# Recurrence stage: the last chunk's y transposition and the next keys' sum of squares issued ahead of the first level's products

## The chip, the cores and the metric

The kernel runs on one core of a Trainium2 chip. The metric is the device time of one execution in microseconds (us); smaller is better. Engines are called by their names in the profile: PE is TensorE, DVE is VectorE, ACT is ScalarE, POOL is GpSimd, SP issues DMAs.

## The reference, cut to what matters

Two encoder layers run one after the other on 512 tokens of width 1024. The second one mixes time with a bidirectional RWKV-7 scan, and the change lies in that scan alone:

```python
kk = heads(k * k_k)
kk = kk / jnp.maximum(jnp.sqrt(jnp.sum(kk * kk, axis=-1, keepdims=True)), 1e-12)   # sum of the keys' squares
...
def step(state, inp):
    r_t, w_t, k_t, v_t, a_t, b_t = inp
    sa = jnp.einsum('bhvk,bhk->bhv', state, a_t)
    state = state * w_t[:, :, None, :] + sa[..., None] * b_t[:, :, None, :] + v_t[..., None] * k_t[:, :, None, :]
    return state, jnp.einsum('bhvk,bhk->bhv', state, r_t)
...
y = ys[0] + ys[1]                                                                  # forward and backward
mu = jnp.mean(y, axis=-1, keepdims=True)
var = jnp.mean(jnp.square(y - mu), axis=-1, keepdims=True)
yn = ((y - mu) * lax.rsqrt(var + GN_EPS)).reshape(B_, S_, D_) * ln_g.astype(f32) + ln_b.astype(f32)
```

## The kernel before, in words

The stage `rwkv_mix` works through 8 chunks, c = 0 to 7, of 128 of the 1024 channels (two heads of 64), each over all 512 tokens, cut in `TC` = 4 blocks of 128. z = 0 is the forward scan, z = 1 the backward one; "side" is the half of a double-buffered tile. Chunk 0 and chunk 7 are written out; chunks 1 to 6 are the two bodies of a hardware loop with three rounds (`over_chunks`), so chunks 1, 3, 5 run one body and chunks 2, 4, 6 the other. Each engine has its own program, its instructions run in the order written, and engines meet at semaphores alone (`wait_ge`).

One chunk on PE, in program order:

1. Five transpositions to token-major tiles (L2507), copied by ACT.
2. Twelve groups of masked products, `products` (L2490), kinds 0, 1, 2 for z = 0 and then for z = 1, two heads each. DVE copies each group out of its PSUM bank into `MT` through a mask (`COPY_PREDICATED`, L2289) and counts it in `prod_out`. DVE does six of these copies, then `rescale` of the last chunk's y (L2264, L2266, into `rm_y`), then the other six. Copies 11 and 12 are those that free banks 2 and 3.
3. Inversion of the triangular matrices in levels 4, 5 and 6. The 16 x 16 blocks on the diagonal are inverted by POOL from data that SP relays through memory, and come back as `rm_T<-inverses` (L2051, semaphore `blocks_loaded`). On each level `double_p` multiplies NT by T into the P bank (L2520, `rm_T,x`) and transposes T (L2538), for z = 0 and z = 1; ACT copies both out (L2436, L2439); `double_q` multiplies these (L2520, `rm_P,x`), and DVE puts the result into T (L2308).
4. `transposed_products` of the next chunk, from which the relay for the next chunk starts, and then the recurrence over four blocks.

`transpose_y(c - 1)` (L2480, 4 instructions) writes bank 2 (`Y_BANK`), from `rm_y`; ACT's `affine` (L2414) reads it, after its copies of level 4. `sum_kk(c + 1)` (L2470, 1 instruction) writes bank 3 (`KK_BANK`), from `rm_sq` (ACT, L2382, of `rm_kk` by DVE, L2192); DVE's L2220 reads it. Both banks are free once `prod_out` has reached `made + 12`. The waits of the first level's products are fewer:

```python
pe.wait_ge(prod_out, made + 5 + z)
pe.wait_ge(blocks_loaded, LANDED * c + LANDED)
...
pe.wait_ge(prod_out, made + 7 + h)      # ahead of the transpositions of T for z = 0
```

Of the kernel before, what the change touches and what calls it, by code (L numbers as in the profile page):

```python
# [1796 lines left out]
def rwkv_mix(K, proj, wo_early):  # L1797
# [22 lines left out]
    with ExitStack() as ctx:  # L1820
# [117 lines left out]
        def pair(lv, z):  # L1938

            return 2 * (lv - FIRST_LEVEL) + z + 1  # L1940

        def turn(lv, z, h):
            return 4 * (lv - FIRST_LEVEL) + 2 * z + h + 1

        def changed(m, z, lv):

            return m.rearrange("p u (k two w) -> p u k two w", two=2, w=1 << lv)[:, :, :, z, :]
# [57 lines left out]
        with nc.Block() as block:  # L2005
# [461 lines left out]
            def _(pe):  # L2467
                def sum_kk(c):
                    pe.wait_ge(kx_squared, c + 1)
                    nc.tensor.matmul(K.ps[KK_BANK][:, :], K.const("ones_sum"), sq[:, :], start=True, stop=True).then_inc(kk_summed, 1)  # L2470

                def sum_bonus(c, side):
                    pe.wait_ge(bonus_ready, c + 1)
                    nc.tensor.matmul(K.ps[Y_BANK][:, :], K.const("ones_sum"), bonus[:, side], start=True,
                                     stop=True).then_inc(bonus_summed, 1)

                def transpose_y(c):
                    pe.wait_ge(yn_ready, c + 1)
                    for b in range(TC):
                        last = nc.tensor.transpose(K.ps[Y_BANK][:, b * P:(b + 1) * P], y[:, b, :], K.const("ident"))  # L2480
                    last.then_inc(yt_done, 1)
# [18 lines left out]
                def body(c, side, first, last_chunk):  # L2500
# [17 lines left out]
                    def eight(z, out, left, right, sem_):  # L2518
                        for u in range(8):
                            last = nc.tensor.matmul(out(u), left(u), right(u), start=True, stop=True)  # L2520
                        last.then_inc(sem_, 1)

                    def double_p(lv, z):
                        if lv > FIRST_LEVEL:
                            pe.wait_ge(inv_out, PER * c + pair(lv - 1, z))
                            pe.wait_ge(p_out, PER * c + pair(lv - 1, z))
                        else:
                            pe.wait_ge(prod_out, made + 5 + z)
                            pe.wait_ge(blocks_loaded, LANDED * c + LANDED)
                        eight(z, lambda u: K.ps[P_BANK + z][:, u * HD:(u + 1) * HD], lambda u: NT[:, 2 * z + u // 4, u % 4, :],  # L2530
                              lambda u: changed(Tm[:, 2 * z + u // 4, u % 4:u % 4 + 1, :], z, lv)[:, 0], p_done)
                        for h in range(2):
                            if turn(lv, z, h) > 2:
                                pe.wait_ge(tt_out, TURNS * c + turn(lv, z, h) - 2)
                            else:
                                pe.wait_ge(prod_out, made + 7 + h)
                            for u in range(4):
                                last = nc.tensor.transpose(K.ps[T_BANK + h][:, u * P:(u + 1) * P], Tm[:, 2 * z + h, u, :],  # L2538
                                                           K.const("ident"))
                            last.then_inc(tt_done, 1)  # L2540

                    def double_q(lv, z):
                        pe.wait_ge(p_out, PER * c + pair(lv, z))
                        pe.wait_ge(tt_out, TURNS * c + turn(lv, z, 1))
                        if lv == FIRST_LEVEL:
                            pe.wait_ge(prod_out, made + 9 + z)
                        t_of = lambda u: TT[:, 2 * z + u // 4, u % 4, :]
                        p_of = lambda u: Pb[:, z, u, :]
                        if lv < NLEV:
                            eight(z, lambda u: K.ps[Q_BANK + z][:, u * HD:(u + 1) * HD], t_of, p_of, q_done)  # L2550
                        else:
                            eight(z, lambda u: K.ps[Q_BANK + z][HEADS[z], u * HD:(u + 1) * HD], p_of,
                                  lambda u: t_of(u)[:, HEADS[1 - z]], q_done)

                    for lv in range(FIRST_LEVEL, NLEV + 1):
                        double_p(lv, 0)
                        double_p(lv, 1)
                        if lv == FIRST_LEVEL:
                            pe.wait_ge(prod_out, made + 12)
                            if not first:  # L2560
                                transpose_y(c - 1)
                            if not last_chunk:
                                sum_kk(c + 1)
                        double_q(lv, 0)
                        double_q(lv, 1)
                        if not last_chunk and lv == FIRST_LEVEL + 1:
                            if not first:
                                pe.wait_ge(ln_ready, c)
                            sum_bonus(c + 1, 1 - side)
# [72 lines left out]
                for z in range(2):  # L2642
                    pe.wait_ge(nt_out[z], 2)
                pe.wait_ge(proj.evacuated, len(proj.outs))
                over_chunks(pe, body)
                transpose_y(DC - 1)
    return infront
# [103 lines left out]
```

## Time and profile before

| | |
|---|---|
| median of 3 runs | 4424.95 us (4422.11 to 4428.83) |
| profiled execution, its own time | 4424.48 us |
| its span | 4422.7 us, mean granted PE clock 0.978 |
| PE busy | 4247.9 us, 96% of the span |
| DVE busy / ACT busy | 2354.2 us / 1444.8 us |
| this stage's recurrence, 2253.1 to 2780.0 us | 526.90 us, PE busy 483.22, DVE 325.07, ACT 207.87; granted clock 0.94 |

Times in the rows are counted from the span's start. The time of an execution is 1.8 us above its span; changes are added to the time. The granted clock of PE is given as a share of full speed: 1.00 is 2.4 GHz, 0.50 is 1.2 GHz, and a number between them means that a stretch had both.

### The profile page before, as it was taken

The page shows a single profiled execution, that of the slowest core. Times are in us where ns is not written, and L with a number is a line of the kernel's source. Part 1 is how long each engine was busy: PE and PEld are TensorE (multiplying, and loading weights), DVE is VectorE, ACT ScalarE, POOL GpSimd, SP SyncE. Part 2 cuts the span into 40 slices and gives each one's busy share as a digit, 9 for nine tenths or more (in the row PEclk, how much of TensorE's full clock was granted, in tenths as well). Part 3 has the DMA queues.
Part 4 walks back from the last instruction along what each step waited for, and adds up shares of the span by engine and source line. Part 5 has one row for each costly group of instructions (what it writes and reads, how often), then busy time and mean ns, then how long its engine had stood idle before and what let it go on. Part 6 is the DMA issues. An engine that isn't in the chain of part 4 may idle for free. (4 is left out here: it accounts for less than half of the span.)

```text
span 4422.7 us, 60489 instructions
## 1 busy us (share of the span) xinstructions
PE 4247.9 (96%) x22436; PEld 3437.5 (78%) x22436; DVE 2354.2 (53%) x3959; ACT 1444.8 (33%) x1977; POOL 460.5 (10%) x389
## 2 busy tenths in 40 slices
PE   6998999999999999998989999799999999999999
PEld 3454888888888888885778889588888888888887
DVE  5763794555234555556356664489455523444444
ACT  2251333333222222223434433333333322222222
POOL 0000341000000000001331231234100000000000
PEclk9998999999999999998989999899999999999999
DMA  6401245556656666644511110224566565555653
GB/s 254 147 1 60 88 140 178 190 207 209 201 169 240 222 240 221 229 169 153 178 52 48 33 44 25 100 85 143 175 210 205 190 212 181 182 199 180 199 185 133
DMA packets 289722, 694.18 MB, mean 157 GB/s; under 512 B 48248, under 2 KB 116344, under 8 KB 281504
## 3 DMA queue, kind: packets, MB, share of 16 engines
q1 hardware_dynamic: 287264, 675.32, 45.0%
q0 software_dynamic: 2304, 16.78, 1.0%
q8 instruction: 100, 1.64, 0.2%
q14 instruction: 54, 0.44, 0.0%
HBM read 534.72 MB, written 157.32 MB: 156 GB/s over the span
## 5 line engine op out<-in xcount | busy, mean ns | idle before, releaser
L1362 DVE TENSOR_TENSOR pe_lo<-pe_raw,pe_hi 128x2048 fp32r<-128x2048 f32 x222 | 508.9, 2292 | 1271.0 <-ACT pe_hi L1131 1271.0
L821 PE MATMUL bank<-pe_hh,pe_hi 128*128 128x512 f32 x2304 | 913.8, 397 | 37.9 <-POOL pe_lo L1235 37.7
L823 PE MATMUL bank<-pe_hh,pe_lo 128*128 128x512 f32 x2304 | 899.6, 390 | 0.0
L822 PE MATMUL bank<-pe_hl,pe_hi 128*128 128x512 f32 x2304 | 899.3, 390 | 0.0
L822 PE MATMUL bank<-pe_al,pe_hi 128*128 128x512 f32 x2048 | 797.2, 389 | 0.0
L821 PE MATMUL bank<-pe_ah,pe_hi 128*128 128x512 f32 x2048 | 797.2, 389 | 0.0
L823 PE MATMUL bank<-pe_ah,pe_lo 128*128 128x512 f32 x2048 | 797.1, 389 | 0.0
L1131 ACT ACTIVATE pe_hi<-pe_raw 128x2048 fp32r<-128x2048 f32 x272 | 520.4, 1913 | 586.7 <-PE bank L823 580.9
L821 PEld LDWEIGHTS bank<-pe_hh,pe_hi 128*128 128x128 f32 x2304 | 433.6, 188 | 127.5 <-POOL pe_lo L1235 39.7
L823 PEld LDWEIGHTS bank<-pe_hh,pe_lo 128*128 128x128 f32 x2304 | 433.1, 188 | 91.1
L822 PEld LDWEIGHTS bank<-pe_hl,pe_hi 128*128 128x128 f32 x2304 | 434.0, 188 | 85.2
L1148 ACT ACTIVATE h<-bank 128x512 f32<-128x512 f32 x256 | 153.4, 599 | 979.2 <-PE bank L823 822.5
L823 PEld LDWEIGHTS bank<-pe_ah,pe_lo 128*128 128x128 f32 x2048 | 384.5, 188 | 79.8
L821 PEld LDWEIGHTS bank<-pe_ah,pe_hi 128*128 128x128 f32 x2048 | 384.5, 188 | 79.7
L822 PEld LDWEIGHTS bank<-pe_al,pe_hi 128*128 128x128 f32 x2048 | 384.5, 188 | 79.7
L1235 POOL TENSOR_TENSOR pe_lo<-pe_raw,pe_hi 128x2048 fp32r<-128x2048 f32 x50 | 237.7, 4754 | 590.1 <-ACT pe_hi L1131 590.1
L1207 ACT ACTIVATE pe_ah<-h 128x512 fp32r<-128x512 f32 x256 | 150.4, 627 | 396.0 <-DVE h L1396 396.0
L1665 POOL TENSOR_TENSOR rp_wl<-rp_wt,rp_wh 128x1024 fp32r<-128x1024 f32 x24 | 59.5, 2479 | 1451.7 <-ACT rp_wh L1754 1451.7
L1404 DVE TENSOR_TENSOR pe_al<-h,pe_ah 128x512 fp32r<-128x512 f32 x256 | 165.6, 688 | 28.7 <-ACT pe_ah L1207 25.5
L1396 DVE TENSOR_TENSOR h<-h,pe_w 128x512 f32<-128x512 f32 x256 | 164.6, 685 | 0.0
L1178 ACT ACTIVATE pe_shared<-bank 128x512 f32<-128x512 f32 x256 | 137.8, 595 | 0.0
L456 PE MATMUL bank<-h,at_wt 128*128 128x512 f32 x288 | 128.3, 598 | 8.7 <-DMA at_wt<-in_w_in 8.7
(311 smaller groups left out, 5026.5 us busy)
## 6 DMA issues: line engine op xcount, KB each, us to landing
pe_raw<-in_stream SPq DMA_DIRECT2D x272, 1024.0 KB, 5.6
acts<-h SPq DMA_DIRECT2D x128, 512.0 KB, 6.8
gates<-pe_shared SPq DMA_DIRECT2D x32, 2048.0 KB, 7.4
pe_w<-gates SPq DMA_DIRECT2D x32, 2048.0 KB, 10.3
h<-acts SPq DMA_DIRECT2D x128, 512.0 KB, 4.1
ada_ring<-in_ada_w SPq DMA_DIRECT2D x32, 768.0 KB, 6.9
at_ada_ring<-in_ada_w POOLq DMA_DIRECT2D x16, 1024.0 KB, 7.5
rwkv_proj<-rp_out SPq DMA_DIRECT2D x64, 256.0 KB, 2.2
```

Of the source, the lines that this page charges most:

```text
L456: last = nc.tensor.matmul(K.ps[m % 3][:, :], wt[:, m % WR, k, :], K.hc(k), start=(k == 0), stop=(k == DC - 1))
L821: nc.tensor.matmul(out, left[0], right[0], start=start, stop=False)
L822: nc.tensor.matmul(out, left[0], right[1], start=False, stop=False)
L823: return nc.tensor.matmul(out, left[1], right[0], start=False, stop=stop)
L1131: nc.scalar.activation(hi[:, side], raw[:, side], ACT.Copy).then_inc(high, 1)
L1148: nc.scalar.activation(K.hc(2 * side + r), K.ps[2 * side + r][:, :], ACT.Gelu_apprx_tanh).then_inc(evacuated, 1)
L1178: nc.scalar.activation(stage[:, e // 4, :, at:at + G], K.ps[4 + QS * slot + q][:, :].rearrange("p (t n) -> p n t", t=G), ACT.Copy, scale=1 ...
L1207: nc.scalar.activation(ah[:, side, r, :], K.hc(4 + 2 * side + r), ACT.Copy).then_inc(a_high, 1)
L1235: nc.gpsimd.tensor_tensor(lo[:, side], raw[:, side], hi[:, side].bitcast(F32), ALU.subtract).then_inc(low, 1)
L1362: nc.vector.tensor_tensor(lo[:, side], raw[:, side], hi[:, side].bitcast(F32), ALU.subtract).then_inc(low, 1)
L1396: nc.vector.tensor_tensor(raw_a, raw_a, w[:, slot, :, 2 * e % W_BLOCKS + r, :], ALU.mult).then_inc(gated, 1)
L1404: nc.vector.tensor_tensor(al[:, side, r, :], K.hc(4 + 2 * side + r), ah[:, side, r, :].bitcast(F32), ALU.subtract).then_inc(a_low, 1)
```

## The change

On the first level the wait for `made + 12` and the two pieces of work behind it, the transposition of the last chunk's y and the sum of the next keys' squares, are written ahead of both `double_p` instead of behind them. Only PE's program changes; DVE, ACT, POOL and SP have the same instructions in the same order.

```diff
                     for lv in range(FIRST_LEVEL, NLEV + 1):
-                        double_p(lv, 0)
-                        double_p(lv, 1)
                         if lv == FIRST_LEVEL:
                             pe.wait_ge(prod_out, made + 12)
                             if not first:
                                 transpose_y(c - 1)
                             if not last_chunk:
                                 sum_kk(c + 1)
+                        double_p(lv, 0)
+                        double_p(lv, 1)
                         double_q(lv, 0)
                         double_q(lv, 1)
```

On PE in chunk 0, between the masked products (L2490) and the first level's `double_q` (L2520 with `rm_P`), which has no y of a chunk before it:

```order
 L2490 MATMUL bank<-rm_R,rm_B 128x128 x8
 L2490 MATMUL bank<-rm_R,rm_C 128x128 x8
+L2470 MATMUL bank<-rm_sq,consts 128x512
 L2520 MATMUL bank<-rm_T,x 128x64 x8
 L2538 MATMUL bank<-consts,rm_T 128x128 x8
 L2520 MATMUL bank<-rm_T,x 128x64 x8
 L2538 MATMUL bank<-consts,rm_T 128x128 x8
-L2470 MATMUL bank<-rm_sq,consts 128x512
```

The sum of squares moved up past both products and both transpositions of T.

On PE in the loop's two bodies (chunks 1 to 6), the place behind the last masked product, where the work is now (the register rows carry the waits on counts that depend on the round; L2528 and L2529 are those of `double_p`):

```order
 L2489 REGISTER_ALU
 L2490 MATMUL bank<-rm_R,rm_C 128x128 x7
+L2557 REGISTER_ALU
+L2480 MATMUL bank<-consts,rm_y 128x128 x4
+L2469 REGISTER_ALU
+L2470 MATMUL bank<-rm_sq,consts 128x512
 L2528 REGISTER_ALU
```

The wait, the four transpositions of y and the sum stand directly behind the masked products.

The same bodies at the end of the first level's `double_p`, where the work was:

```order
 L2520 MATMUL bank<-rm_T,x 128x64 x8
 L2538 MATMUL bank<-consts,rm_T 128x128 x8
-L2559 REGISTER_ALU
-L2480 MATMUL bank<-consts,rm_y 128x128 x4
-L2469 REGISTER_ALU
-L2470 MATMUL bank<-rm_sq,consts 128x512
 L2543 ISA
```

There the first `double_q` (L2543 and behind) now follows the second `double_p` directly. In chunk 7 the transposition of y moves in the same way, and there is no sum.

## Rows read from the trace of the kernel before

**Rows 1.** Who waited for whom, whole recurrence: us in total, times, longest.

```profile
PE bank L2520 <- DMA rm_T<-inverses: 14.3, 5, 4.5
```

**Rows 2.** Timeline of chunk 1: start us, us, engine, line, instruction.

```profile
2321.86 1.50 PE L2490 MATMUL bank<-rm_R,rm_C 64*128 64x128 f32 x15
2326.53 2.46 PE L2520 MATMUL bank<-rm_T,x 128*128 128x64 f32 x16 [3.17 <-DMA rm_T<-inverses]
...
2333.49 0.60 PE L2480 MATMUL bank<-consts,rm_y 128*128 128x128 f32 x4
2333.93 1.02 PE L2470 MATMUL bank<-rm_sq,consts 128*128 128x512 f32 x2
2334.79 3.68 PE L2520 MATMUL bank<-rm_P,x 128*128 128x64 f32 x32
```

**Rows 3.** Timeline of chunk 1, DVE: its last six masked copies.

```profile
2324.57 3.74 DVE L2289 COPY_PREDICATED rm_MT<-rm_tri,bank 128x512 f32<-128x512 uint32 x6
```

**Rows 4.** Timeline of chunks 2 and 6: last masked copies and first product.

```profile
2388.93 3.74 DVE L2289 COPY_PREDICATED rm_MT<-rm_tri,bank 128x512 f32<-128x512 uint32 x6
2390.88 3.67 PE L2520 MATMUL bank<-rm_T,x 128*128 128x64 f32 x16 [3.23 <-DMA rm_T<-inverses]
...
2649.41 3.72 DVE L2289 COPY_PREDICATED rm_MT<-rm_tri,bank 128x512 f32<-128x512 uint32 x6
2652.69 3.68 PE L2520 MATMUL bank<-rm_T,x 128*128 128x64 f32 x16 [4.54 <-DMA rm_T<-inverses]
```

**Rows 5.** Timeline of chunks 3 and 7: the same two rows.

```profile
2458.80 2.00 PE L2520 MATMUL bank<-rm_T,x 128*128 128x64 f32 x16
2459.30 3.81 DVE L2289 COPY_PREDICATED rm_MT<-rm_tri,bank 128x512 f32<-128x512 uint32 x6
...
2715.42 1.97 PE L2520 MATMUL bank<-rm_T,x 128*128 128x64 f32 x16 [0.17 <-DMA rm_T<-inverses]
2715.99 3.80 DVE L2289 COPY_PREDICATED rm_MT<-rm_tri,bank 128x512 f32<-128x512 uint32 x6
```

**Rows 6.** Timeline of chunk 0.

```profile
2253.04 7.34 DVE L2289 COPY_PREDICATED rm_MT<-rm_tri,bank 128x512 f32<-128x512 uint32 x12
2258.06 3.67 PE L2520 MATMUL bank<-rm_T,x 128*128 128x64 f32 x16
2260.28 0.45 DVE L2192 TENSOR_SCALAR rm_kk<-rm_infront,cols 128x512 f32<-128x512 f32 x1
2260.77 0.63 ACT L2382 ACTIVATE rm_sq<-rm_kk 128x512 f32<-128x512 f32 x1 [26.38 <-DVE rm_kk L2192]
```

**Rows 7.** Timeline: a DVE copy and the PE instruction that waits for it.

```profile
2741.06 0.69 DVE L2311 COPY x<-bank 64x512 f32<-64x512 f32 x1 [0.24 <-PE bank L2520]
2741.81 0.49 PE L2605 MATMUL bank<-rm_S,rm_A 128*128 128x128 f32 x2 [0.90 <-DVE x L2311]
```

**Rows 8.** Busy time by stretch: us, busy by engine (instructions), granted clock, DMA share, GB/s.

```profile
core 0: us, PE busy (x) PEld busy (x) DVE busy (x) ACT busy (x) POOL busy (x), PEclk, DMA share, GB/s
2253.76:2273.43 19.67, 19.67 (x114) 18.35 (x115) 15.34 (x21) 7.66 (x11) 2.51 (x1) 0.59 0.06 21
2326.53:2334.79 8.26, 8.26 (x55) 7.78 (x55) 1.78 (x3) 3.77 (x7) 0.00 (x0) 0.79 0.01 2
2390.88:2400.02 9.14, 9.14 (x55) 8.66 (x56) 1.79 (x3) 3.78 (x7) 0.00 (x0) 0.71 0.01 2
2458.80:2465.43 6.63, 6.63 (x57) 6.15 (x56) 4.31 (x7) 3.56 (x7) 0.03 (x1) 1.00 0.01 2
2652.69:2662.32 9.63, 9.63 (x55) 9.15 (x56) 0.44 (x1) 3.78 (x7) 0.00 (x0) 0.67 0.01 2
2715.42:2721.16 5.74, 5.74 (x53) 5.74 (x54) 4.36 (x7) 2.69 (x6) 0.00 (x0) 1.00 0.66 251
```

**Rows 9.** Timeline of chunk 1, level 5 (PE, ACT) and ACT's wait ahead of it.

```profile
2335.72 0.63 ACT L2394 ACTIVATE rm_norm<-rm_norm 128x512 f32<-128x512 f32 x1 [0.65 <-DVE rm_norm L2220]
...
2341.23 1.08 ACT L2439 ACTIVATE x<-bank 128x512 f32<-128x512 f32 x2
...
2342.71 1.04 PE L2538 MATMUL bank<-consts,rm_T 128*128 128x128 f32 x8
2343.59 3.68 PE L2520 MATMUL bank<-rm_P,x 128*128 128x64 f32 x32
```

## The prediction

> **What bounds the kernel now.** I read the page first: PE is busy 96% of the span, and the recurrence holds 43.7 of its idle microseconds (526.90 less 483.22, in the table). So a microsecond on PE's path in that stage should be a microsecond of the time. I then read the list of waits of the stage. The wait that matters at the edited place is that of the first level's first product for the inverted diagonal blocks, 14.3 us over five chunks [rows 1]. Then I read the timeline of every chunk around that product, on PE and DVE together, because the edit puts another wait (12 masked copies) and two pieces of work in front of it. Three things are to be seen.
>
> First, the work moved is short and directly on PE's path. In chunk 1 the transposition of y starts at 2333.49, the sum at 2333.93 and `double_q` at 2334.79, with no gap: 1.30 us together, 0.44 for y and 0.86 for the sum [rows 2].
>
> Second, there is an idle stretch into which it seems to fit. In chunk 1 PE sits idle 3.17 us for the DMA before 2326.53 [rows 2], in chunk 2 3.23, in chunk 6 4.54 [rows 4]; chunk 4 repeats chunk 2 with 3.15. In chunk 7 the wait is 0.17 and in chunk 3 there is none [rows 5]; chunk 5 repeats chunk 3. In chunk 0 there is none either.
>
> Third, and this decides it, the twelfth masked copy is later than the landing everywhere. In chunk 1 DVE's last six copies end at 2324.57 + 3.74 = 2328.31, which is 1.78 us after the first product has begun [rows 2, 3]. PE's wait at the old place never cost anything, since `double_p` takes five and more microseconds. At the new place it stands in front of everything.
>
> **The change part by part.** Nothing is added or removed but places; PE issues the same instructions. I split each chunk at two times: W, the end of the wait behind the masked products, and Q, the start of `double_q`. Between W and Q lies the same set of work before and after (y, sum, both `double_p`), only in another order. So the shift of Q is the shift of W plus the change of what the clock costs between the two.
>
> *The shift of W.* The new W is the end of the twelfth copy plus the time of a semaphore; a DVE copy that ends at 2741.75 releases PE at 2741.81, so 0.06, and I take 0.1 [rows 7]. The y that is transposed is written by DVE before its last six copies, so it costs no wait of its own; the squares are ready as well, except in chunk 0.
> - Chunk 1: 2328.31 + 0.1 - 2326.53 = 1.88 [rows 2, 3].
> - Chunk 2: 2392.67 + 0.1 - 2390.88 = 1.89 [rows 4]. Chunk 4 is the same pattern, 1.96.
> - Chunk 6: 2653.13 + 0.1 - 2652.69 = 0.54 [rows 4].
> - Chunk 3: 2463.11 + 0.1 - 2458.80 = 4.41 [rows 5]. Chunk 5 is the same pattern, 4.48.
> - Chunk 7: 2719.79 + 0.1 - 2715.42 = 4.47 [rows 5].
> - Chunk 0: the twelfth copy ends at 2260.38, but the sum needs the squares. DVE makes the keys after its copies, ACT squares them until 2261.40, so 2261.40 + 0.1 - 2258.06 = 3.44 [rows 6].
>
> The sum is 1.88 + 1.89 + 1.96 + 0.54 + 4.41 + 4.48 + 4.47 + 3.44 = 23.1 us.
>
> *What is queued behind the wait, and who waits for it.* Behind it on PE stand both `double_p`, so ACT's copies of P and of the transposed T, `double_q`, DVE's copies into T, the two further levels, the next chunk's `transposed_products`, and with them the relay of the diagonal blocks. All of that is later by the shift; so is the landing for the next chunk, which is measured from `transposed_products`. The masked copies of the next chunk shift by the same amount, since PE's products precede them. The eight shifts therefore add up, and none is given back by a longer or shorter DMA wait. After the change the DMA wait should not be seen at all: the landing is earlier than the copies.
>
> *What the early sum gives.* DVE gets its sum and ACT its square root (0.65 us waited for in chunk 1) sooner [rows 9]. The saving of 1.30 us behind `double_p` is real only if ACT keeps up: on level 5 its copies of the transposed T end at 2342.31, the first of them about 0.54 earlier, at 2341.8, and PE needs that one at 2342.71, 0.9 later [rows 9]. PE comes 1.30 earlier and ACT 0.65, which leaves some 0.25. I take 0; below zero it would cost a few tenths in each of seven chunks, 2 us in all.
>
> *The clock.* Rows show that each long wait ahead of the first product is followed by a stretch at 1.2 GHz. The same work from W to Q takes 6.63 us in chunk 3, granted clock 1.00, behind no wait; 8.26 in chunk 1 (0.79, wait 3.17); 9.14 in chunk 2 (0.71, wait 3.23); 9.63 in chunk 6 (0.67, wait 4.54) [rows 4, 8, 2]. The clock so costs 1.63, 2.51 and 3.00 there, 1.64 in chunk 4, 8.8 us together; in chunk 7, which took 5.74 at 1.00 [rows 8], and in 3 and 5 it costs nothing. After the change chunks 1 to 7 each wait 4.3 to 5.1 us. Bounds: the half clock might pass entirely during the longer waits and cost nothing (-8.8), or cost as much as in chunk 6 in all seven chunks (7 x 3.00 - 8.8 = +12.2). By length of wait all seven are nearest to chunk 6, but how much of the slow stretch falls on work differs from chunk to chunk for similar waits (1.63 and 2.51), so I take a little less, 2.7 each: 18.9 - 8.8 = +10.1. Chunk 0 runs at mean 0.59 until 2273.43 already [rows 8]; its wait may end the slow stretch sooner or later by half of 3.44, 1.7 either way, and I take 0.
>
> The Trainium skill, in "TensorE: Matmul & The Clock Gate", section "HAM oscillation — how this bites in real kernels", says that a kernel which makes TensorE wait before every group of matmuls begins each group with a throttled clock and pays for the warming each time. The trace agrees in four chunks (0.79, 0.71, 0.67 behind waits; 1.00 behind none). By that rule chunks 3, 5 and 7 become slow starters too, as in the sum; without it the sum would be 23.1 alone.
>
> **Sum.** 4424.48 + 23.1 + 10.1 = 4457.7; the profiled execution lies 0.5 below the median, so I predict 4457.5 us.
>
> **Rivals.**
> - *The wait decides, the clock does not get worse* (a slow stretch passes in the wait itself). For it: in chunk 1 only part of the work behind a 3.17 us wait was slow. Against: chunk 6. Time 4424.5 + 23.1 + (0 to -8.8) = 4438.8 to 4447.6. Chance 0.14.
> - *The work fits into the DMA wait*: y and sum run while the blocks are on the way, and PE saves 1.30 us in each of chunks 1, 2, 4, 6, and nothing elsewhere: 4424.5 - 5.2 = 4419.3, faster than before, at least 4410.5 if it also spared all 8.8 us of the clock. It decides from the point where the twelfth copy ends 1.3 us ahead of the landing; the rows have it 1.78 us behind at chunk 1 and 0.44 behind at best [rows 2 to 4]. Only if DVE's copies, which go through the last masked products without pause, ran ahead of the trace would it come. Chance 0.03.
> - *The wait is absorbed*: the path from W does not set the stage's end, because DVE or the relay is later anyway, or the change does nothing. For it: DVE and ACT are close behind PE on level 5. Against: the relay starts from PE's products, and DVE's and ACT's work on each level waits for PE's. Time 4424.5 within 8.8. Chance 0.03.
> - *More is lost*: ACT becomes late on level 5 (2 us), chunk 0's clock stays low longer (1.7), all starts cost 3.00 (2.1): 4457.5 + 5.8 = 4463.3. Chance 0.15.
>
> **How the numbers follow.** The forecast, with 4450 to 4461 as its own range, has 0.65. A measurement of this kernel tells 0.2%, 8.8 us, from no change. The range from 4444 to 4463.5 takes in the forecast, the better half of the first rival and most of the last. Slower is the forecast, the first rival and the last, 0.94; same 0.03; faster 0.03.
>
> **What would show each step.** In the profile of the changed kernel PE's wait before the first level should be for DVE's masked copies (L2289) in chunks 1 to 7, standing in front of the transposition of y (L2480), about 5 us in chunks 1, 2, 4, 6 and 4.3 to 4.5 in chunks 3, 5, 7; in chunk 0 in front of L2470, some 3.2 us, for ACT's square. The wait for `rm_T<-inverses` should be gone. `double_q` should follow the last transposition of T with no gap. The stretch from W to Q should show a granted clock near 0.7 in chunks 3, 5 and 7, which had 1.00. The recurrence should last 33 us longer, and everything outside should last the same. The prediction is wrong if the masked copies end before the landing, if the recurrence grows by much more than the waits and the clock explain, or if chunks 3, 5 and 7 keep 1.00 (then about 4449).

## The result and the profile after

| | before | after |
|---|---|---|
| median | 4426.59 us (4422.11 to 4428.83, 4 runs) | 4457.15 us (4454.46 to 4457.77, 4 runs) |
| ratio, 95% interval | | 1.0073 [1.0060, 1.0085] |
| span of the profiled execution | 4422.7 us | 4456.0 us |
| recurrence, first masked copy to the next stage's first product | 2253.04 to 2776.80 = 523.76 us | 2251.86 to 2810.26 = 558.40 us |

The change makes the kernel slower by 0.73%, 30.6 us between the medians and 33.3 us between the profiled executions. The recurrence alone holds 34.6 us of it; the rest of the program takes 1.3 us less, which is small beside what executions of one kernel differ by. Three executions in the runs below (5578.79 us of "DVE's copies early", 6186.06 and 8695.22 us of the kernel before) stand far above all others and are left out of medians and ratios.

In the list of waits of the recurrence (us in total, times, longest) the entry for the DMA of the diagonal blocks [rows 1] is gone. In its place stand:

```profile
PE bank L2480 <- DVE rm_MT L2289: 34.4, 7, 5.1
PE bank L2470 <- ACT rm_sq L2382: 3.4, 1, 3.4
```

The seven waits are those of chunks 1 to 7, in front of the transposition of y. 14.3 us of waiting has become 37.8. The timeline of chunk 1, which answers to [rows 2, 3]:

```profile
2324.49 3.72 DVE L2289 COPY_PREDICATED rm_MT<-rm_tri,bank 128x512 f32<-128x512 uint32 x6
...
2321.78 1.49 PE L2490 MATMUL bank<-rm_R,rm_C 64*128 64x128 f32 x15
2328.27 1.12 PE L2480 MATMUL bank<-consts,rm_y 128*128 128x128 f32 x4 [4.99 <-DVE rm_MT L2289]
2329.18 1.92 PE L2470 MATMUL bank<-rm_sq,consts 128*128 128x512 f32 x2
2330.89 2.46 PE L2520 MATMUL bank<-rm_T,x 128*128 128x64 f32 x16
2333.18 1.04 PE L2538 MATMUL bank<-consts,rm_T 128*128 128x128 f32 x8
2334.06 1.90 PE L2520 MATMUL bank<-rm_T,x 128*128 128x64 f32 x16
2335.80 1.05 PE L2538 MATMUL bank<-consts,rm_T 128*128 128x128 f32 x8
2336.68 3.68 PE L2520 MATMUL bank<-rm_P,x 128*128 128x64 f32 x32
```

The reader is to see three things. The copies end at 2324.49 + 3.72 = 2328.21 and PE starts at 2328.27: the twelfth copy ends the wait. The sum now runs at the slow clock (1.71 us from its start to the first product; 0.86 in [rows 2]). And the first product starts at 2330.89 behind the sum, with no wait for the blocks left in front of it. In chunk 3, which had no wait at all [rows 5]:

```profile
2464.61 3.72 DVE L2289 COPY_PREDICATED rm_MT<-rm_tri,bank 128x512 f32<-128x512 uint32 x6
...
2468.39 0.97 PE L2480 MATMUL bank<-consts,rm_y 128*128 128x128 f32 x4 [4.75 <-DVE rm_MT L2289]
```

and in chunk 0 [rows 6]:

```profile
2260.36 2.03 PE L2470 MATMUL bank<-rm_sq,consts 128*128 128x512 f32 x2 [3.40 <-ACT rm_sq L2382]
```

The stretches from W to Q of chunks 0 to 7 (columns as in [rows 8]):

```profile
2260.36:2269.82 9.46, 9.46 (x50) 8.43 (x51) 6.76 (x8) 3.46 (x6) 2.51 (x1) 0.64 0.00 0
2328.27:2336.68 8.41, 8.41 (x54) 7.38 (x55) 0.69 (x1) 2.26 (x5) 0.00 (x0) 0.77 0.01 2
2394.66:2405.60 10.94, 10.94 (x55) 9.91 (x55) 0.69 (x1) 2.48 (x5) 0.00 (x0) 0.58 0.01 1
2468.39:2476.64 8.25, 8.25 (x55) 7.21 (x55) 0.69 (x1) 2.26 (x5) 0.00 (x0) 0.79 0.01 2
2534.48:2545.48 11.00, 11.00 (x54) 9.96 (x55) 0.69 (x1) 2.47 (x5) 0.00 (x0) 0.58 0.01 1
2608.86:2616.94 8.08, 8.08 (x54) 7.05 (x55) 0.69 (x1) 2.26 (x5) 0.00 (x0) 0.81 0.01 2
2674.62:2685.52 10.90, 10.90 (x54) 9.86 (x55) 0.69 (x1) 2.47 (x5) 0.00 (x0) 0.59 0.01 2
2743.06:2753.99 10.93, 10.93 (x53) 10.93 (x53) 0.00 (x0) 2.99 (x5) 0.00 (x0) 0.50 0.10 38
```

The mean granted clock from W to Q is now between 0.50 and 0.81 in every chunk. The table gives the loss by chunk, from these starts and ends and those of before. The first column is how much later W comes, counted from the Q of the chunk before (in chunk 0 from the first masked copy); the second is how much longer the stretch from W to Q became:

| chunk | W, predicted | W, measured | W to Q, predicted | W to Q, measured |
|---|---|---|---|---|
| 0 | 3.44 | 3.48 | 0 | -2.40 |
| 1 | 1.88 | 1.84 | 1.1 | 0.15 |
| 2 | 1.89 | 1.89 | 0.2 | 1.80 |
| 3 | 4.41 | 4.01 | 2.7 | 1.62 |
| 4 | 1.96 | 1.82 | 1.1 | 2.73 |
| 5 | 4.48 | 4.50 | 2.7 | 1.46 |
| 6 | 0.54 | 0.21 | -0.3 | 1.27 |
| 7 | 4.47 | 4.44 | 2.7 | 5.19 |
| sum | 23.1 | 22.2 | 10.1 | 11.8 |

The 34.0 us of the measured columns and 0.6 behind the last Q (2721.16 to 2776.80 before, 2753.99 to 2810.26 after) are the recurrence's 34.6.

### The profile page after: what moved, and what is told of

It is laid out like the page before. It is cut to its first block and busy times, and to the rows that moved or that the text cites. A ratio compares the mean times of both kernels' runs of the same rounds, so it can differ in the third digit from the quotient of the medians.

```text
span 4456.0 us, 60489 instructions
## 1 busy us (share of the span) xinstructions
PE 4260.0 (96%) x22436; PEld 3447.6 (77%) x22436; DVE 2355.0 (53%) x3959; ACT 1444.8 (32%) x1977; POOL 460.2 (10%) x389
## 5 line engine op out<-in xcount | busy, mean ns | idle before, releaser
L821 PE MATMUL bank<-pe_hh,pe_hi 128*128 128x512 f32 x2304 | 914.2, 397 | 37.8 <-POOL pe_lo L1235 37.7
```

The source lines that it names most:

```text
L821: nc.tensor.matmul(out, left[0], right[0], start=start, stop=False)
```

## The experiments

All edits are to the changed kernel or to the one before, as said; ratios are to the kernel before. The runs were made on three chips, each beside its own executions of the kernel before, so the ratios compare better than the medians do. In the first four, y and sum mean `transpose_y(c - 1)` and `sum_kk(c + 1)`.

**The wait alone.** In the kernel before, only the wait is moved.

```diff
+                        if lv == FIRST_LEVEL:
+                            pe.wait_ge(prod_out, made + 12)
                         double_p(lv, 0)
                         double_p(lv, 1)
                         if lv == FIRST_LEVEL:
-                            pe.wait_ge(prod_out, made + 12)
                             if not first:
                                 transpose_y(c - 1)
```

> Only the wait for the twelfth masked copy is moved ahead of the first level's products; the transposition of y and the sum stay at their old place. Theory (the wait costs, not the order of the work): the same shift of the wait's end in chunks 1 to 7, y and sum again between the products and double_q, so about the changed kernel's time, 4455 to 4458 us; chunk 0 waits for the copy alone and not for the squares, 1 us less. Rival (the two pieces of work cost where they now stand): close to the kernel before, 4425 to 4430.

Measured: 4455.33 us, ratio 1.0062 [1.0049, 1.0076]. In its list of waits:

```profile
PE bank L2520 <- DVE rm_MT L2289: 36.1, 8, 5.2
```

and in the timeline of its chunk 1:

```profile
2329.87 3.67 PE L2520 MATMUL bank<-rm_T,x 128*128 128x64 f32 x16 [5.16 <-DVE rm_MT L2289]
```

The wait alone, with every piece of work at its old place, makes up nearly the whole loss (29 us between medians, 22 to 34 by the interval, of 31). Within that interval, the order of the work is not what costs. The profiled execution was the slowest of the five, 4466.58 us; its stretches from W to Q in chunks 1 to 7 add up to 76.2 us, where those of the changed kernel add up to 68.5.

**Between the two `double_p`.** Against the kernel before:

```diff
                         double_p(lv, 0)
-                        double_p(lv, 1)
                         if lv == FIRST_LEVEL:
                             pe.wait_ge(prod_out, made + 12)
                             ...
+                        double_p(lv, 1)
```

> Wait, transposition of y and sum stand between the first level's double_p for z = 0 and that for z = 1. Theory: PE comes to the wait 2.7 us or more after the first product's start. In chunks 1, 2, 4 and 6 the twelfth copy is there by then (1.8, 1.8, 1.9 and 0.4 us after that start in the kernel before), in chunks 3, 5 and 7 (4.3 to 4.4 us) PE still waits 1.7 us: 5 us more than before, 4430 to 4433. Rival (ahead of any double_p work the two pieces are harmful, by order): near the changed kernel, 4450 or more.

Measured: 4430.01 us, ratio 1.0005 [0.9996, 1.0014]. The wait has cover again from the first `double_p`. In the list of waits that for the DMA is back, and of those for the copies at this place a little is left:

```profile
PE bank L2520 <- DMA rm_T<-inverses: 17.2, 6, 4.9
...
PE bank L2480 <- DVE rm_MT L2289: 2.4, 2, 1.2
```

The list has two waits of 2.4 us together where three of 1.7 were expected. The interval (2 us less to 6 us more) takes in the expected 5 us as well as nothing, so the experiment excludes the rival but does not measure the remainder. That y and sum stand ahead of a `double_p` costs next to nothing once the wait is covered.

**Chunk 7 alone.** In the kernel before, a flag `early` puts the block ahead of the products, else it stays behind them: `early = lv == FIRST_LEVEL and last_chunk`.

> The change in chunk 7 alone. Theory: wait's end 4.4 us later, and as there is then a wait of 4.5 us, a half-clock stretch on top, 5.2 us in the changed kernel's trace: 4432 to 4437. Rival (no clock cost, only the wait): 4431. Rival (the loss of a chunk is absorbed later): 4426 to 4428.

Measured: 4433.58 us, ratio 1.0012 [1.0002, 1.0021]. Its trace has a wait of 4.52 us in chunk 7 and a stretch of 8.98 us at 0.62, where [rows 8] has 5.74 at 1.00:

```profile
2712.38:2721.36 8.98, 8.98 (x52) 8.98 (x53) 0.00 (x0) 2.47 (x5) 0.00 (x0) 0.62 0.04 16
```

So in this trace one chunk that used to start at full clock pays 4.5 us for the wait (W counted from the Q of chunk 6: 57.63 us, 53.10 before) and 3.2 more for the clock. That the loss reaches the end rests on the median alone, with an interval of 1 to 9 us: the execution that was profiled was the fastest of the eleven (4424.96, the slowest took 4440.59), helped by stretches of only 8.3 us in chunks 1, 2, 4 and 6. The interval does not tell the expected 6 to 11 us from the rival without a clock cost (5).

**Chunks 2, 4 and 6 alone.** The same with `early = lv == FIRST_LEVEL and side == 0 and not first`.

> The change in chunks 2, 4 and 6 alone, those where a wait for the DMA stands ahead of the first product. Theory (shifts add up): the wait's ends later by 1.9, 1.8 and 0.2 to 0.5, clock cost higher by 1.3 to 2.7 in each: 8 to 10 us more, 4434 to 4437. Rival (the work fills a wait that is there anyway, so no loss where there is one): 4420 to 4427.

Measured: 4430.06 us, ratio 1.0009 [1.0000, 1.0018], 0 to 8 us. Where PE had a DMA wait of 3 us or more to fill, the move shows no gain. The list of waits has those for the copies, three of about 5 us:

```profile
PE bank L2480 <- DVE rm_MT L2289: 15.2, 3, 5.1
```

and the stretches from W to Q of chunks 2, 4 and 6 are:

```profile
2392.59:2400.49 7.90, 7.90 (x55) 6.87 (x56) 0.69 (x1) 2.26 (x5) 0.00 (x0) 0.83 0.01 2
2523.16:2533.91 10.75, 10.74 (x54) 9.71 (x55) 0.69 (x1) 2.46 (x5) 0.00 (x0) 0.60 0.01 2
2656.65:2667.22 10.57, 10.57 (x54) 9.54 (x55) 0.69 (x1) 2.47 (x5) 0.00 (x0) 0.61 0.01 2
```

I expected 8 to 10 us and got 4 at the medians. The stretches add up to 29.2 us, those of [rows 8] and of chunk 4 to 27.0, so the clock added 2.2 here and not the 5.8 of the changed kernel's trace. The W shifts (1.83, 1.92 and 0.08, counted as above) came as expected. The expectation failed in the clock term. That term differs from execution to execution: chunk 1, whose code is untouched here, took 11.54 us from its first product to Q in this trace and 8.26 in that of the kernel before.

**The changed kernel with a busy PE in the waits.** To the changed kernel, products of constants whose results are overwritten:

```diff
+                    if not first:
+                        pe.wait_ge(prod_out, made + 5)
+                        for _ in range(20):
+                            nc.tensor.matmul(K.ps[P_BANK][:, 0:P], K.const("ones_sum"), K.const("cos")[:, 0:P],
+                                             start=True, stop=True)
                     for lv in range(FIRST_LEVEL, NLEV + 1):
                         if lv == FIRST_LEVEL:
                             pe.wait_ge(prod_out, made + 12)
```

> The changed kernel, with 20 small products of constants (128x128, 0.22 us each at the full clock, 4.4 us) that PE issues into the free P bank while it waits for the twelfth copy, in chunks 1 to 7; their results are overwritten. Theory (the half clock is the second part of the loss): the waits' ends stay, the stretch from the wait to double_q falls to 6.63 us (5.74 in chunk 7) from 8.1 to 11.0, 23 us in all: 4434 to 4440. Rival (the stretch is long for another reason, such as ACT or the order): 4455 or more.

Measured: 4433.70 us, ratio 1.0019 [1.0010, 1.0028]; 23.4 us less than the changed kernel. Its stretches from W to Q, chunks 1, 2, 3 and 7, against those of after:

```profile
2328.46:2334.98 6.52, 6.52 (x57) 6.04 (x55) 0.69 (x1) 2.25 (x5) 0.00 (x0) 1.00 0.00 0
2392.63:2399.20 6.57, 6.57 (x54) 6.09 (x55) 0.69 (x1) 2.25 (x5) 0.00 (x0) 1.00 0.00 0
2463.80:2470.38 6.58, 6.58 (x57) 6.10 (x55) 0.69 (x1) 2.26 (x5) 0.00 (x0) 1.00 0.00 0
2726.09:2731.80 5.71, 5.71 (x53) 5.71 (x53) 0.00 (x0) 2.25 (x5) 0.00 (x0) 1.00 0.01 4
```

The same work takes 5.7 to 6.6 us at 1.00; chunks 1 to 7 together take 45.1 us for the 68.5 of the changed kernel, which is the 23.4 us of the medians. y begins no sooner and the work is the same, so this is the clock (in chunk 1 of this trace the filling even ran on to 2328.62, past the end of the copies at 2327.38, and y began 1.1 us late). So 23 us is the clock's share of the changed kernel in chunks 1 to 7, of which the kernel before paid 8.8 in its trace too. In "TensorE: Matmul & The Clock Gate", section "HAM oscillation — how this bites in real kernels", the Trainium skill advises, for thin matmuls, an order of the loop that does all of a tile's products before it waits for a DMA, so that TensorE keeps its full clock. Products that compute nothing keep the clock at 1.00 in the seven stretches here.

**The same, in chunks 2, 4, 6 or in chunks 1, 3, 5, 7.** Again to the changed kernel; the condition of the filling is `side == 0 and not first`, or `side == 1`.

> The changed kernel, with the 20 small products of constants in the wait of chunks 2, 4 and 6 alone. Theory: the stretch from the wait to double_q falls there from 10.9 to 6.6 us, 13 us in all, and stays at 8 to 11 in the other chunks: 4443 to 4446. Rival (only the odd chunks' and the last one's starts, fast before, carry the clock's share): 4453 or more.

> The changed kernel, with the 20 small products in the wait of chunks 1, 3, 5 and 7 alone. Theory: 1.8 + 1.6 + 1.5 + 5.2 us less, 10 in all: 4446 to 4449; together with the run before about the 23 us that filling all seven waits gave. Rival (the half clock of one chunk hangs on what the other chunks do): the two savings do not add up to 23.

Measured: 4446.52 us, 1.0047 [1.0033, 1.0061], and 4442.60 us, 1.0037 [1.0023, 1.0052]. That is 10.6 and 14.6 less than the changed kernel, 25.2 together, against 23.4 for all seven. The savings add up within what these medians can tell; the first came a little short of what was expected (13), the second beyond it (10). In the traces the filled chunks did what was expected of them, 6.5 to 6.6 us each (5.7 in chunk 7). What differed were the chunks left alone. With the even ones filled, chunks 1, 3, 5 and 7 took 8.55, 8.75, 10.76 and 10.93 us, 3.3 more than in the changed kernel's trace; with the odd ones filled, chunks 2, 4 and 6 took 8.62, 10.47 and 8.54, 5.2 less. Whether the filling of other chunks does that, or only chance from one execution to the next, one profile of each cannot tell.

**The kernel before with a busy PE in its DMA waits.** 13 such products ahead of the first level, in chunks 2, 4 and 6 of the kernel before.

> The kernel before, with 13 such small products (2.9 us at the full clock) in the wait for the DMA in chunks 2, 4 and 6. Theory: these chunks' clock cost of 2.5, 1.6 and 3.0 us goes away: 4417 to 4422. Rival (the clock cost is not due to the wait): 4425 to 4430.

Measured: 4417.35 us, ratio 0.9979 [0.9970, 0.9988], 8 us faster. The timeline of its chunk 2, which waits for the DMA as before, yet starts and stays at the full clock:

```profile
2389.68 3.17 PE L2558 MATMUL bank<-consts 128*128 128x128 f32 x26
2394.35 2.00 PE L2520 MATMUL bank<-rm_T,x 128*128 128x64 f32 x16 [1.50 <-DMA rm_T<-inverses]
```

The stretches from the first product to Q in chunks 2 and 6:

```profile
2394.35:2400.97 6.62, 6.62 (x54) 6.15 (x55) 0.43 (x1) 3.55 (x7) 0.00 (x0) 1.00 0.01 2
2651.48:2659.74 8.26, 8.26 (x55) 7.78 (x56) 0.16 (x1) 3.77 (x7) 0.00 (x0) 0.79 0.01 2
```

In chunk 6 the filling ended 1.77 us before the first product and the clock still fell; in chunk 2, with a gap of 1.50, it did not. The profiled execution was the slowest of the eleven (4422.25 us).

**DVE's copies early.** To the kernel before, in chunks 2, 4 and 6: DVE centres and rescales the last y behind all twelve copies.

```diff
-                    if not first:
+                    late = side == 0 and not first
+                    if not first and not late:
                         center(c - 1)
 ...
-                        if z == 0 and not first:
+                        if z == 0 and not first and not late:
                             rescale(c - 1)
+                    if late:
+                        center(c - 1)
+                        rescale(c - 1)
```

ACT's `deviation(c - 1)` moves behind `scale_keys` under the same condition.

> The kernel before, where in chunks 2, 4 and 6 DVE does the centring and rescaling of the last y behind its twelve masked copies and not ahead of and between them (ACT's square root moved to match). Theory: copies end 4 us sooner, before the landing, but nothing on the path waits for them, so 4424 to 4429. Y is ready some 4 us before its transposition.

Measured: 4427.29 us, ratio 1.0006 [0.9998, 1.0015]. As expected, nothing on the path waited for those copies. But earlier copies free the banks of the masked products earlier, so PE is through with those sooner (5.6 us from first to last in chunk 2, 7.3 before) and waits longer for the DMA: 17.3 us in five waits, the longest 5.4, where [rows 1] has 14.3 and 4.5. The stretches behind these waits took 9.18, 12.00 and 11.72 us in chunks 2, 4 and 6 of its trace, where the kernel before had 9.14, 8.27 and 9.63.

**The same, and the sum ahead of the products.** Beside the edit of the run before:

```diff
                     for lv in range(FIRST_LEVEL, NLEV + 1):
+                        early = lv == FIRST_LEVEL and side == 0 and not first
+                        if early:
+                            pe.wait_ge(prod_out, made + 12)
+                            sum_kk(c + 1)
                         double_p(lv, 0)
                         double_p(lv, 1)
                         ...
-                            if not last_chunk:
+                            if not last_chunk and not early:
                                 sum_kk(c + 1)
```

> As the one before, and the sum of squares with the wait for the twelfth copy ahead of the first products in chunks 2, 4 and 6; y stays. Theory: with the copies done before the landing the moved work does fit into the DMA wait, and saves 0.86 us in each of three chunks: 2.6 us less than the kernel of the run before, up to 5 with less clock cost. Rival (work ahead of the products always costs): slower than the run before.

Measured: 4428.31 us, ratio 1.0006 [0.9997, 1.0016]. The medians show no gain over the run before, but with intervals of 4 us either way they cannot tell the expected 2.6 from nothing. In the traces chunks 2, 4 and 6, each counted from the Q of the chunk before to its own, take 199.1 us here and 201.2 there. In its chunk 2:

```profile
2377.52 7.49 DVE L2290 COPY_PREDICATED rm_MT<-rm_tri,bank 128x512 f32<-128x512 uint32 x12 [0.95 <-PE bank L2497]
...
2385.14 1.69 PE L2477 MATMUL bank<-rm_sq,consts 128*128 128x512 f32 x2 [3.30 <-DVE rm_MT L2290]
2386.92 3.68 PE L2527 MATMUL bank<-rm_T,x 128*128 128x64 f32 x16
```

After 3.30 us of waiting the sum runs at the slow clock, 1.78 us from its start to the first product and not 0.86. The hole (the idle stretch in front of the first product) takes the sum, but the clock gives it twice its length.

**The same, with a busy PE.** 13 products of constants ahead of the wait, in chunks 2, 4 and 6.

> The kernel with DVE's copies early and the sum of squares in the DMA wait of chunks 2, 4 and 6, and 13 small products of constants ahead of the wait for the twelfth copy, so that PE's clock stays full. Theory: sum in the wait at its full-clock length, 0.86 us each, and no slow stretch: 2.6 us less than the kernel before with the same filling (4417.35), 4413 to 4417. Rival (the wait for the copies stays the later one, or the late y costs as much): 4417 to 4421.

Measured: 4409.63 us (4406.00 to 4412.86), ratio 0.9964 [0.9952, 0.9977]. It is faster than the kernel before by 16 us and than the changed one by 47.5, and faster than I expected (4413 to 4417). Chunk 2:

```profile
2383.10 3.17 PE L2565 MATMUL bank<-consts 128*128 128x128 f32 x26
2386.50 1.12 PE L2477 MATMUL bank<-rm_sq,consts 128*128 128x512 f32 x2 [0.23 <-DVE rm_MT L2290]
2388.23 2.00 PE L2527 MATMUL bank<-rm_T,x 128*128 128x64 f32 x16 [0.61 <-DMA rm_T<-inverses]
```

The sum fits whole into the DMA wait, of which 0.61 us is left. From the chunk's first masked product to Q takes 16.45, 15.86 and 16.44 us in chunks 2, 4 and 6, where the kernel before with the filling alone took 18.26, 17.01 and 20.14. That is 6.7 us in the traces, of which 2.6 was expected. From the first product to Q it is 5.76 us in each of the three, at the full clock, for 6.62, 6.62 and 8.26: 2.6 us for the sum that is gone from there, and 1.6 for chunk 6, where the clock no longer fell. The sum shortens the gap behind the filling, which may be why. The other 2.5 us lie ahead of the first product, which came sooner after the first masked product (10.69, 10.09 and 10.67 us for 11.64, 10.39 and 11.88). These are the chunks' landings, which differ between traces of other kernels as well; no run shows why.

## Why the prediction was right, step by step

The forecast was 4457.5 us and the measurement 4457.15. The hit is closer than the working deserves. The sum gives 4457.7 for the profiled execution, which lay 0.5 below the median, so the forecast of the median should have been 4458.2 and not 4457.5: the half microsecond went the wrong way. And the base (4424.5) lay some 2 us under the median of before. The loss of 33.2 us that was forecast stands against 30.6 measured between medians and 33.3 between profiled executions.

*The shift of W.* Right by place, releaser and size: 22.2 us measured, 23.1 predicted. The twelfth copy ends the wait in chunks 1 to 7, the squares in chunk 0. Moving the wait alone gives the loss; covering it with one `double_p` takes all but a few microseconds away. The shift does not hang on the clock behind it: between the two filled kernels, the changed one with all waits filled and the one before with three, the same column of W adds up to 21.6 us. The waits themselves were 4.75, 5.00 and 4.54 us in chunks 3, 5 and 7, a little above the 4.3 to 4.5 that were given as a sign.

*No shift is given back.* Right, by the trace: the DMA wait is gone from the list, and each chunk has its own shift when W is counted from the Q of the chunk before. The partial runs say less. Chunk 7 alone cost 7.4 us between medians and chunks 2, 4, 6 alone 3.9, together 11.3 with some 6 either way, where the columns above have 19.4 for these four chunks (9.6 and 9.7). Chunks 0, 1, 3 and 5 were not run alone.

*What the early sum gives.* Right at 0: `double_q` follows the last transposition with no gap (2335.80 and 2336.68 in chunk 1 of after, the pitch of 0.88 that it has in [rows 9]).

*The clock.* The mechanism was right and the sum near (11.8 us for 10.1), but by terms that cancel, and both lay outside the bounds that were set. Chunks 1 to 7 cost 14.2 us more than before, where the bound above was 12.2. That bound took chunk 6's 3.00 us for the worst that a start can cost. Against the full-clock lengths the changed kernel paid 1.8, 1.6 and 1.5 in chunks 1, 3 and 5, but 4.3, 4.4 and 4.3 in chunks 2, 4 and 6 and 5.2 in chunk 7: 23.0 us, not the 18.9 of seven times 2.7. The clocks in chunks 3, 5 and 7 were 0.79, 0.81 and 0.50, where about 0.7 was given as a sign. In chunk 0, put at 0 with 1.7 either way, the profiled stretch was 2.4 shorter. That shortening is no gain of the change. The kernel before had an unlucky chunk 0 when it was profiled, 11.86 us at 0.50. Of the seven traces whose chunk 0 has the old code, five took 7.3 us at 0.93 to 0.96 and two 11.7 and 11.9; the four with the new order took 9.5 to 9.9. So the early sum more likely costs chunk 0 one or two microseconds. The trace of the run with only chunk 7 changed has the first row here; the second is that of the kernel before:

```profile
2257.64:2264.96 7.32, 6.84 (x51) 6.16 (x51) 7.25 (x9) 4.62 (x8) 2.53 (x1) 0.94 0.00 0
```

```profile
2258.06:2269.92 11.86, 11.86 (x52) 10.87 (x52) 9.64 (x12) 5.11 (x8) 2.51 (x1) 0.50 0.00 0
```

So a clock term read from one execution is good to a few microseconds for each stretch, and the prediction's bounds for it (-8.8 to +12.2, and 1.7 either way in chunk 0), drawn from one execution, were too narrow. The hit to within 1 us was partly luck: 4.1 us too little in chunks 1 to 7 met 2.4 too much in chunk 0 and the low base.

*The rivals.* That the clock gets no worse is refuted by the trace (chunks 3, 5 and 7, at 1.00 before, fell to 0.79, 0.81 and 0.50) and by the filled run, where the clock alone changes and 23 us go, far more than the 8.8 that the kernel before paid. That the work fits into the DMA wait was refuted for this order. Its condition holds for the sum, the only piece that was tried: with the copies ahead of the landing and the clock held up, it does fit, and the kernel is faster, by 16 us, of which the filling alone gives 8. With the copies early but the clock low, no gain could be told from noise. The transposition of y was not tried there.

## What to carry to other kernels

A hole in front of an instruction takes moved work only if all that the work waits for is there before the hole ends; compare the end of the last producer with the end of the hole, place by place. An in-order engine charges the wait of a moved piece to everything behind it. A wait that was free behind five microseconds of work costs, when it stands first, all the time by which it ends later than what the engine waited for there before: 4.0 to 4.5 us in chunks 3, 5 and 7, but 1.8 to 1.9 in chunks 1, 2 and 4, which had a DMA wait there. And on TensorE a wait can cost twice, since part of what follows it ran at half clock here: products that are thrown away, issued in the wait, made the changed kernel 23 us faster without making y begin sooner. They helped the kernel before as well (8 us for three waits), so not all of the 23 belongs to the change.

## What the runs showed that I had not expected

The same wait is followed by slow stretches of very different length. Chunk 1 has a DMA wait of 3.17 us in the kernel before, and the stretch behind it took 8.26 us [rows 2, 8]. With the filling in the even chunks alone, chunk 1 has the same code and a wait of 3.19 us, and took 11.54 at a mean of 0.56:

```profile
2325.30:2336.84 11.54, 11.54 (x55) 11.06 (x55) 1.76 (x3) 4.09 (x7) 0.00 (x0) 0.56 0.01 1
```

On one chip, the kernel before ranged over 14 us (4419.07 to 4433.32 in 34 runs), and the changed kernel with all waits filled over 5 (4431.66 to 4436.74 in 11). The times of the kernel before go with the granted clock of the whole execution: the seven runs with 0.980 or 0.981 took 4419.07 to 4425.17 us, the five with 0.976 or 0.977 took 4429.98 to 4433.32. So the clock is a main source of that spread. That it is this stage's clock is likely from the filled kernel's narrower range, but was not tested by itself.
